# Weight remainders written in place in the ring, eight buffers for rounded halves

## What was changed

The remainder of a half is written over the raw half, in place in the ring (`ring_lo` is the ring's memory seen as fp32r), and `split_lo` is gone. `split_hi` has eight buffers in place of four, in the same amount of memory altogether. A slot of the ring is loaded again only when TensorE has used both its halves (`used`, `mixer_used`, `mix_done` in place of `lo`, `mixer_lo`, `pool_lo`). The other operations of ScalarE and VectorE move to later places between the units, gates and the rows after folds above all; the tanh of the next pass's first gate moves from the end of a pass to the start of the next, and TensorE's scatters of the previous output come one unit later.

```diff
@@ -57,7 +57,8 @@
 RING = 8
 BLK = 4 * 512
 HALF = BLK // 2
-SPLITS = 4
+SPLITS = 8
+HELD = 4
...
         split_hi = sb("split_hi", [P, SPLITS, HALF], F32R)
-        split_lo = sb("split_lo", [P, SPLITS, HALF], F32R)
         cat = sb("cat", [P, 4 * D], F32R)
+        ring_at = nc.sbuf_base
         ring = sb("ring", [P, RING, BLK])
+        ring_lo = nc.alloc_sbuf_tensor_at("ring_lo", [P, RING, BLK], F32R, offset=ring_at)
...
-                eng.wait_ge(mixer_lo, 2 * (b + 1 - (len(DIRECT_BLOCKS) if b > DIRECT0 else 0)))
+                eng.wait_ge(mixer_used, 2 * (b + 1 - (len(DIRECT_BLOCKS) if b > DIRECT0 else 0)))
 
         def raw_half(slot, half, n=HALF):
             return ring[:, slot, half * HALF:half * HALF + n]
+
+        def lo_half(slot, half, n=HALF):
+            return ring_lo[:, slot, half * HALF:half * HALF + n]
...
         def wait_released(eng, l, p, order, j, first=0):
 
-            u = units_before(order, j + 1)
-            if split_units(order, j) == 1:
-                wait_used(eng, l, p, first * PASS_UNITS + u)
-            else:
-                eng.wait_ge(moe[l]["lo"], unit_at(p, first * PASS_UNITS + u))
+            wait_used(eng, l, p, first * PASS_UNITS + units_before(order, j + 1))
...
-                        sp.wait_ge(pool_lo, 2 * (owner - POOL0 + 1))
+                        sp.wait_ge(mix_done, 2 * (owner - POOL0 + 1))
...
-                    sp.wait_ge(moe[l]["lo"], 2 * (j - HEAD_BLOCKS + 1))
+                    wait_used(sp, l, 0, 2 * (j - HEAD_BLOCKS + 1) - HEAD_UNITS)
...
-                split_to(min(j + 1, SPLITS))
+                split_to(min(j + 1, HELD))
...
-            def pool_split(u, last_pass=None):
+            def pool_split(u, last_pass):
                 if u % 2 == 0:
                     act.wait_ge(pool_in[u // 2], 16)
-                if u >= SPLITS:
-                    act.wait_ge(mix_done, 2 * (u // 2 - 1))
-                else:
-                    wait_used(act, 0, last_pass, units_before(LAST, 4 * len(LAST)) - SPLITS + u + 1)
+                wait_used(act, 0, last_pass, units_before(LAST, 4 * len(LAST)) - SPLITS + u + 1)
...
                     if not first_pass:
-                        split(p, 0, 4)
+                        split(p, 0, 1)
+                        act.wait_ge(m["misc_out"], p * 2 + 1)
+                        tanh(p, 0)
+                        split(p, 1, 7)
+                        wait_used(act, l, p, 0)
                         y_hi()
-                        split(p, 4, 12)
+                        split(p, 7, 14)
                         wait_used(act, l, p, 8)
                         act.wait_ge(m["scattered"], p * 4 - 2)
                         lower_rows(p, 0, "u")
...
-                    split(p, 12, 18)
+                    split(p, 14, 18)
                     turned(0)
                     act.wait_ge(m["misc_done"], p * 2 + 2)
                     copy(pickT[:], ps[:, BANK_P, 0:NT * P].rearrange("p (t s) -> p t s", t=NT)).then_inc(m["misc_out"], 1)
-                    split(p, 18, 20)
+                    split(p, 18, 21)
                     wait_used(act, l, p, 16)
                     lower_rows(p, 1, "g")
-                    split(p, 20, 22)
+                    split(p, 21, 23)
                     tanh(p, 1)
-                    split(p, 22, 24)
+                    split(p, 23, 26)
...
-                    split(p, 86, 87)
+                    split(p, 87, 88)
                     slot_weights(p + 1)
-                    split(p, 87, 88)
-                    act.wait_ge(m["misc_out"], p * 2 + 3)
-                    tanh(p, EPG)
...
-                    for u in range(SPLITS - 1):
+                    for u in range(SPLITS - 2):
                         pool_split(u, last_pass)
                 wait_used(act, l, last_pass, units_before(LAST, 4 * len(LAST)))
                 copy(y_last, ps[:, BANK_Y + 2:BANK_Y + 4, :].rearrange("p b n -> p (b n)")).then_inc(m["y_hi"], 1)
                 if l == 0:
+                    pool_split(SPLITS - 2, last_pass)
                     pool_split(SPLITS - 1, last_pass)
...
-                        low(split_lo[:, u % SPLITS, :], raw_half(moe_slot(l, j), h), split_hi[:, u % SPLITS, :]) \
+                        low(lo_half(moe_slot(l, j), h), raw_half(moe_slot(l, j), h), split_hi[:, u % SPLITS, :]) \
                             .then_inc(m["lo"], 1)
...
-                        split(p, 0, 1)
+                        split(p, 0, 2)
                         gate(p, 0)
-                        split(p, 1, 4)
+                        split(p, 2, 7)
                         y_lo(p - 1, 0)
-                        split(p, 4, 6)
                         y_lo(p - 1, 1)
-                        split(p, 6, 8)
+                        split(p, 7, 10)
                         add_y(p - 1, 0)
-                        split(p, 8, 11)
+                        split(p, 10, 13)
                         add_y(p - 1, 1)
-                        split(p, 11, 12)
+                        split(p, 13, 14)
                         add_y(p - 1, 2)
-                        split(p, 12, 13)
-                    times_up(0, 13)
-                    split(p, 13, 15)
+                    times_up(0, 14)
+                    split(p, 14, 17)
...
-                        return unit(u % SPLITS, k, n)
+                        return unit(u % SPLITS, moe_slot(l, j), h, k, n)
...
-                            if q == 0:
+                            if q == 1:
                                 scatter(p - 1, 1)
-                            if q == 1:
+                            if q == 2:
                                 scatter(p - 1, 2)
-                            if q == 4:
+                            if q == 5:
                                 scatter(p - 1, 3)
...
```

More of the change, by code:

```diff
@@ L799, in _ @@
                 last.then_inc(normed_hi, 1)
-                split_to(min(j + 1, SPLITS))
+                split_to(min(j + 1, HELD))
             for b in range(4):
                 norm(0, [(t, b, x_loaded[b], 32) for t in range(NT)])
-                split_to(SPLITS + b + 1)
+                split_to(HELD + b + 1)
             def gate_tanh(i):
@@ L1000, in split @@
                         copy(split_hi[:, u % SPLITS, :], raw_half(moe_slot(l, j), h)).then_inc(m["hi"], 1)
-                split(0, -8, -5)
+                split(0, -8, -4)
                 act.wait_ge(exp_in, 2 * l + 1)
@@ L1025, in moe_act @@
                 for i in range(8):
-                    if i == 7:
-                        act.wait_ge(gathered, 8 * l + 8)
-                        split(0, -5, -4)
                     act.wait_ge(gathered, 8 * l + max(2 if i < 4 else 4, i + 1))
@@ L1101, in one_pass @@
                         tanh(p, 0)
-                        split(p, 11, 12)
+                        split(p, 11, 14)
                         wait_used(act, l, p, 8)
                         lower_rows(p, 0, "u")
-                    split(p, 12, 18)
+                    split(p, 14, 18)
                     turned(0)
@@ L1108, in one_pass @@
                     copy(pickT[:], ps[:, BANK_P, 0:NT * P].rearrange("p (t s) -> p t s", t=NT)).then_inc(m["misc_out"], 1)
-                    split(p, 18, 20)
+                    split(p, 18, 21)
                     wait_used(act, l, p, 16)
                     lower_rows(p, 1, "g")
-                    split(p, 20, 22)
+                    split(p, 21, 23)
                     tanh(p, 1)
-                    split(p, 22, 24)
+                    split(p, 23, 26)
                     slots_hi(p, 2)
-                    split(p, 24, 34)
+                    split(p, 26, 36)
                     wait_used(act, l, p, 30)
                     lower_rows(p, 1, "u")
-                    split(p, 34, 40)
+                    split(p, 36, 40)
                     turned(1)
-                    split(p, 40, 42)
+                    split(p, 40, 43)
                     wait_used(act, l, p, 38)
                     lower_rows(p, 2, "g")
-                    split(p, 42, 44)
+                    split(p, 43, 45)
                     tanh(p, 2)
-                    split(p, 44, 46)
+                    split(p, 45, 48)
                     slots_hi(p, 3)
-                    split(p, 46, 56)
+                    split(p, 48, 58, LAST if last_pass else MID)
                     wait_used(act, l, p, 52)
@@ L1131, in one_pass @@
                     if last_pass:
-                        split(p, 56, 62, LAST)
+                        split(p, 58, 62, LAST)
                         turned(2)
-                        split(p, 62, 64, LAST)
+                        split(p, 62, 66, LAST)
                         wait_used(act, l, p, 60)
                         lower_rows(p, 3, "g")
-                        split(p, 64, 66, LAST)
+                        split(p, 66, 68, LAST)
                         tanh(p, 3)
-                        split(p, 66, 72, LAST)
+                        split(p, 68, 74, LAST)
```

(122 more changed lines are left out.)

## The program it belongs to

```python
def hier_moe(x, norm_w, wg, bg, we, be, w_gate, w_up, w_down):
    h = rms_norm(x, norm_w).reshape(-1, D)
    ...                                   # top-1 of 4 groups, then top-2 of its 4 experts
    y = jnp.zeros((T, D), jnp.float32)
    for e in range(N_EXPERTS):
        a = jax.nn.silu(h @ w_gate[e]) * (h @ w_up[e])
        y = y + combine[:, e:e + 1] * (a @ w_down[e]).astype(jnp.float32)
    return x + y.reshape(B, S, D).astype(x.dtype)

def reference(...):
    for l in range(DEPTH):                # DEPTH = 2
        # layer 0: attention and convolution between two projections; layer 1: pooling mixer
        x = even_layer(...) if l % 2 == 0 else odd_layer(...)
        x = hier_moe(x, ...)
    return x
```

## Baseline

| what | us |
|---|---|
| time, median of 3 runs | 1606.94 (1605.27 to 1608.39) |
| the profiled execution, its own time | 1608.32 |
| its span in the trace | 1606.4 |
| TensorE (PE) busy | 1512.7 (94%) |
| VectorE (DVE) busy | 1335.7 (83%) |
| ScalarE (ACT) busy | 1056.8 (66%) |
| remainder of a half, DVE L1229, x796 | 934.4, 1215 ns each |
| rounding of a half, ACT L756, x796 | 817.0, 1054 ns each |
| data moved | 471.55 MB, mean 294 GB/s |

### One profiled run, no edit

How to read it: one execution, slowest core, us unless ns; L and a number is a source line. 1 busy time by engine, 2 the same in 40 slices (tenths; PEclk the granted TensorE clock), 3 DMA queues, 4 the chain that set the end, 5 groups by cost and what they waited for, 6 DMA issues and landing times.

```text
span 1606.4 us, 20929 instructions
## 1 busy us (share of the span) xinstructions
PE 1512.7 (94%) x6750; PEld 1121.3 (70%) x6750; DVE 1335.7 (83%) x1741; ACT 1056.8 (66%) x1358; POOL 13.2 (1%) x23
## 2 busy tenths in 40 slices
PE   8999899998899999999999999899998999999998
PEld 8997794677666666766666667666666676666675
DVE  4898989666899889888889977789989888898996
ACT  5444342254878767767777775577867776787784
POOL 0000100000000000000000000000000000000000
PEclk9999999999899999999999999999999999999999
DMA  8964542443889989988989993289998998998994
GB/s 238 368 225 130 164 140 90 157 157 114 304 338 393 370 318 380 396 316 335 377 314 380 396 370 105 79 304 360 400 345 334 377 352 322 358 400 311 368 394 162
DMA packets 159756, 471.55 MB, mean 294 GB/s; under 512 B 20922, under 2 KB 40844, under 8 KB 159284
## 3 DMA queue, kind: packets, MB, share of 16 engines
q1 hardware_dynamic: 158148, 466.85, 77.6%
q10 hardware_dynamic: 1520, 3.59, 0.6%
HBM read 468.30 MB, written 4.21 MB: 294 GB/s over the span
## 4 chain that ended last, share of the span: by engine, by line
PE 57%; DVE 26%; issue 10%; ACT 5%; DMA 1%; SPq 0%; DVEq 0%; POOL 0%; ACTq 0%
DVE split_lo L1229 19%; PE ps L1993 10%; PE ps L1995 10%; PE ps L1994 10%; PE ps L2404 7%; PE ps L2370 4%; PE ps L2381 4%; ACT split_hi L756 3%; PE ps L2371 3%; PE ps L2074 3%; DVE x_sb L1752 1%; PE ps L2339 1%; PE ps L2300 1%; PE ps L1974 1%; ACT cat L756 1%
## 5 line engine op out<-in xcount | busy, mean ns | idle before, releaser
L1229 DVE TENSOR_TENSOR split_lo<-ring,split_hi 128x1024 fp32r<-128x1024 f32 x796 | 934.4, 1215 | 165.4 <-ACT split_hi L756 162.3
L756 ACT ACTIVATE split_hi<-ring 128x1024 fp32r<-128x1024 f32 x796 | 817.0, 1054 | 280.1 <-PE ps L1995 169.3
L2370 PE MATMUL ps<-split_hi,cat 128*128 128x512 f32 x1024 | 444.9, 434 | 59.2 <-DVE split_lo L1229 58.9
L2371 PE MATMUL ps<-split_lo,cat 128*128 128x512 f32 x1024 | 412.8, 403 | 0.0
L2370 PEld LDWEIGHTS ps<-split_hi,cat 128*128 128x128 f32 x1024 | 198.7, 194 | 203.8 <-DVE split_lo L1229 155.7
L1993 PE MATMUL ps<-split_hi,cat 128*128 128x512 f32 (+1 forms) x592 | 248.0, 419 | 8.2 <-DVE cat L1229 8.1
L1994 PE MATMUL ps<-split_lo,cat 128*128 128x512 f32 (+1 forms) x592 | 230.0, 388 | 0.0
L1995 PE MATMUL ps<-split_hi,cat 128*128 128x512 f32 (+1 forms) x592 | 229.9, 388 | 0.0
L2371 PEld LDWEIGHTS ps<-split_lo,cat 128*128 128x128 f32 x1024 | 199.3, 195 | 30.9
L1993 PEld LDWEIGHTS ps<-split_hi,cat 128*128 128x128 f32 x592 | 111.8, 189 | 53.2 <-issue 24.3
L1994 PEld LDWEIGHTS ps<-split_lo,cat 128*128 128x128 f32 x592 | 111.8, 189 | 27.8 <-issue 8.1
(11 more groups left out here) (237 smaller groups left out, 1153.4 us busy)
## 6 DMA issues: line engine op xcount, KB each, us to landing
ring<-in_w_gate SPq DMA_DIRECT2D x128, 1024.0 KB, 5.6
ring<-in_w_up SPq DMA_DIRECT2D x128, 1024.0 KB, 8.4
ring<-in_w_down SPq DMA_DIRECT2D x128, 1024.0 KB, 7.8
ring<-in_w_in_e SPq DMA_DIRECT2D x16, 1024.0 KB, 6.6
ring<-in_w_out_e SPq DMA_DIRECT2D x16, 1024.0 KB, 5.1
ring<-in_w_in_e SPq DMA_DIRECT2D x30, 512.0 KB, 4.9
ring<-in_pool_w_o SPq DMA_DIRECT2D x4, 1024.0 KB, 8.3
ring<-in_w_in_e SPq DMA_DIRECT2D x12, 256.0 KB, 6.0
```

Of the source, the lines that this page charges most:

```text
L756: return nc.scalar.activation(out, in_, ACT.Copy, scale=scale)
L1229: return tt(dst, full, hi.bitcast(F32), ALU.subtract)
L2370: mm(ps[:, bank, :], tokens, hi[:, k, :], start=q == 0 and k == 0, stop=False)
L2371: last = mm(ps[:, bank, :], tokens, lo[:, k, :], start=False, stop=q == 7 and k == 1)
```

## Measured

The kernel now needs 5.7% less time.

| kernel | median us | runs |
|---|---|---|
| before | 1606.11 | 4 (1602.58 to 1608.39) |
| changed | 1514.03 | 4 (1511.76 to 1514.60) |

The ratio is 0.9426, 95% interval 0.9406 to 0.9446: 92 us less. That is outside the range of the prediction (1550 to 1602) on the fast side.

The account below looks back on a forecast made before the run. TensorE was taken to set the expert passes' pace, its remaining idle time coming from a loop of shallow buffers. Gains of 33 and 5 us less 5 us for starved loads: 1606.9 - 38 + 5 = 1574 us, range 1550 to 1602.

Parts of the forecast that it names:

- the deeper buffers: Expert passes, TensorE's wait before gate and up products: doubling the lead of four halves returns 33 us of 58.9 us.
- the later places: Later folds, gates and y copies, expected to interrupt less: about 5 us gained.
- loads that start later: Ring blocks held until TensorE has used them, so loads are issued some halves later: 5 us lost to starved moments.
- the loop of buffers: VectorE waits 162.3 us for ScalarE, which waits 177.2 and 88.0 us for TensorE to free one of four buffers.
- 58.9 us: TensorE's idle time before gate and up products, waiting for VectorE's remainder; a bit over half was expected back.
- a busy share of 95%: Expert passes: TensorE sets the pace, about 95 us busy in every 100.
- 12 us of slack: VectorE, busy about 87 us in 100, can spend its 12 us of slack in 100 ahead of TensorE.

## Afterwards

### Why the prediction was wrong

**The sum, part by part.** The prediction gave 33 us to the deeper buffers, 5 us to the later places, and took off 5 us for loads that start later. Measured one after the other: in place and the later release alone, 1606.3 -> 1604.3 us (ratio 0.9997, interval 0.9981 to 1.0014, so nothing); eight buffers in place of four with the operations at their old places, -> 1566.86 us (37.4 us less); the operations at their new places, -> 1514.03 us (52.8 us less). The step that failed is the second term: moving the operations was sized at 5 us and is worth 53 with eight buffers.

**The main cause.** The lead is the number of weight halves (units) that VectorE has ready ahead of TensorE. The time was lost because this lead ran out in the stretches of gate and up products, and the gain came from a lead that lasts through it, which takes both eight buffers and places that let ScalarE fill them. Each part alone shows it: eight buffers with the old places give 37 of the 92 us; the new places with four buffers make the kernel 25 us slower (1629.6 us); both together give all of it. The parts don't add up: each is worth what the other lets it be.

The traces show the lead run out. This is TensorE before, in a stretch of gate and up products. A unit is four of these products, L2370, L2371, L2370, L2371 (start us, duration us):

```profile
623.42 0.39 PE L2370 MATMUL ps<-split_hi,cat 128*128 128x512 f32 x1
...
624.34 0.39 PE L2370 MATMUL ps<-split_hi,cat 128*128 128x512 f32 x1
...
626.83 0.39 PE L2371 MATMUL ps<-split_lo,cat 128*128 128x512 f32 x1
627.13 0.50 PE L2370 MATMUL ps<-split_hi,cat 128*128 128x512 f32 x1
627.47 0.40 PE L2371 MATMUL ps<-split_lo,cat 128*128 128x512 f32 x1
...
628.27 0.50 PE L2370 MATMUL ps<-split_hi,cat 128*128 128x512 f32 x1
...
629.41 0.51 PE L2370 MATMUL ps<-split_hi,cat 128*128 128x512 f32 x1
```

From 623.42 to 627.13 us four units pass, the first in 0.92 us (623.42, 624.34): the lead of four. Then a unit takes 1.14 us (627.13, 628.27, 629.41). That is VectorE's pace, as its own row of the same time says, nine remainders in 10.31 us:

```profile
624.72 10.31 DVE L1229 TENSOR_TENSOR split_lo<-ring,split_hi 128x1024 fp32r<-128x1024 f32 x9 [0.42 <-ACT split_hi L756]
```

In such a stretch TensorE is the faster engine, by 0.23 us a unit; it is the slower one in the down products, with six products that start 0.23 us apart for a unit and the raw ones besides, and there VectorE builds its lead. Between two down stretches stand 16 gate and up units, and in most such stretches TensorE's longest other work, turning the activations (2.2 us), comes only behind 14 of them. Up to there the pace takes 14 x 0.23 = 3.2 us of lead, and VectorE's gate (0.74 us), the next expert's token slots (1.2 to 1.3) and the product with "up" (0.67) take 2.0 to 2.6 us more, together some 5 to 6 us. Four units are 4 x 0.91 = 3.6 us, eight are 7.3 us (an estimate from these rows). In the changed kernel the same products go on at 0.91 us a unit:

```profile
629.19 0.39 PE L2361 MATMUL ps<-split_hi,cat 128*128 128x512 f32 x1
...
630.10 0.39 PE L2361 MATMUL ps<-split_hi,cat 128*128 128x512 f32 x1
...
631.01 0.39 PE L2361 MATMUL ps<-split_hi,cat 128*128 128x512 f32 x1
```

**Why the places matter so much.** With eight buffers and the old places ScalarE waited for TensorE 39.1 us ahead of row copies, 57.0 ahead of tanh and 121.4 ahead of turned activations, with roundings behind it in its order; with the new places 6.9, 41.3 and 113.9 us. The row copies' wait is what nearly went. A row copy that waits until TensorE has used unit 29 and stands right behind the rounding of unit 33 holds the lead at four (units 30 to 33), however many buffers there are; two units later in the order, behind unit 35, it may be six. But row copies are not all of it: with only the pass start at the old places their wait is as small (5.4 us) and 23.4 us are lost; the copies of a pass's output wait 27.1 us there, 16.8 in the changed kernel. How the effect divides among the operations is not shown. The prediction said that the loop of buffers limits the lead, which is right, but took the number of buffers for the lead. By the code, the order of the instructions is a second limit, and at these places it stood at the same four. Putting only the start of each pass back to the old places cost 23.4 of the 52.8 us (1537.4 us), so the effect is spread over the pass as well.

**Why the size was wrong.** The prediction took 58.9 us, TensorE's idle time before the gate and up products, as what there was to win, and a busy share of 95% as a sign that little was left. Both hide the wait. The slow units above have no idle time: their first product is written down as 0.50 us long instead of 0.39 and begins before the product ahead of it has ended (626.83 + 0.39 is later than 627.13). (The profile models the ends of products; their starts show the same delay, 1.14 us a unit in place of 0.91.) TensorE's busy time fell by 59 us (1512.7 -> 1453.5) with the same 6750 products. Most of that "busy" was waiting: gate and up products of 0.45 us or more, those of the clock's low stretches (below) left out, fell from 284 to 78, which at 0.23 us each is about 47 us (an estimate); the low stretches account for up to 15 more. The weight loads, which are short and aren't stretched so, carried the right row: they waited 155.7 us for VectorE, and 26.2 us after. Even the term that came out near its number did so by luck: with eight buffers and old places the idle row only went from 58.9 to 49.0 us, while the weight loads' wait fell from 155.7 to 98.2. The row of the window also says 88.13 us of VectorE in 100, where the prediction read about 87; its 12 us of slack are right. The Trainium skill, "Perfetto Trace Analysis", section "Identifying the Most-Contended Engine", says that the busy share of matmuls is a poor measure of how near a kernel is to its limit, and names the weight loads' busy share as a good one. This case's traces agree: that share was 70% before and 75% after, where the matmuls' was 94% and 96%.

**The clock.** Part of the gain may have come through TensorE's granted clock, which the prediction left out. In the passes before it stood at 0.50 (1.2 GHz) in nine stretches of 3.4 us, in the changed kernel's passes in none (1.00, 2.4 GHz). One of the nine, with the wait ahead of it (starts and durations, then the window's row):

```profile
670.11 0.50 PE L2370 MATMUL ps<-split_hi,cat 128*128 128x512 f32 x1 [0.78 <-DVE split_lo L1229]
...
674.42 0.63 PE L2370 MATMUL ps<-split_hi,cat 128*128 128x512 f32 x1
674.84 0.63 PE L2371 MATMUL ps<-split_lo,cat 128*128 128x512 f32 x1
```

```profile
673.00:676.40 3.40, 3.40 (x9) 2.60 (x9) 2.06 (x3) 1.55 (x3) 0.00 (x0) 0.50 1.02 405
```

Products start 0.42 to 0.43 us apart there in place of 0.23. Ahead of each of the nine, by 2.4 to 3.1 us, TensorE had ended a wait of 0.71 to 0.82 us for a remainder, so they belong to the waits that the change removes. At half speed nine such stretches cost at most 9 x 3.4 / 2 = 15 of the 92 us (an estimate). With eight buffers and the old places there were eleven, at most 19 of the 52.8 us that the places are worth, and with only the pass start at the old places three. So the clock may add to the effect of the places but can't be the whole of it; its share was not measured by itself.

**The step against.** Holding a ring block until TensorE has used it was feared to starve the loads. With that alone the kernel took 1604.3 us, and the passes moved 356 GB/s (358 before). Sixteen halves were enough. The time between the layers' passes is 137.2 to 140.0 us in all kernels with eight buffers and 132.2 to 133.3 in all with four, in place or not, so the later release doesn't make the extra 6.1 us; which part of the reordered pooling start does was not tried.

**What ends the gain.** The changed kernel's passes move 395 GB/s. With 110 us of TensorE's products left out they moved 406 GB/s, flat, and the kernel took 1479.9 us, only 34 us less. In its passes VectorE was busy 437.0 of 445.3 us. So a limit, of the transfers or of VectorE, lies some 13 us a layer below the changed kernel's pass time; which of the two ended the gain there was not separated. The Trainium skill, "DMA: Bandwidth & Descriptors", section "Where 436 GB/s comes from", gives a ceiling of 435 GB/s for the ports of a core; the traces stay below it, full slices of 10 us being 407 to 416 GB/s.

### What to carry to other kernels

Where two engines feed each other through buffers and each is the faster in some stretches, work out the lead for the longest stretch in which the consumer is faster (units x difference in pace, and the producer's other work), not from average busy shares. Then check both limits on the lead: the number of buffers, and every operation in the producer's order that waits for the consumer; they have to be raised together, and raising one alone can even cost time. For what TensorE may gain, compare the pitch of its products in different stretches and read the waits of its weight loads, since its idle row and its busy share leave out a good part.

### What the runs showed of the hardware

In the profile the recorded duration of a product at the head of a unit whose remainder came late grows, to 0.50 or 0.51 us from 0.39, often with no idle time noted before it. Where the granted clock stood at 0.50, products of the same size started 0.42 to 0.43 us apart and were recorded at 0.63 us; in the passes before such stretches stood behind waits of 0.71 to 0.82 us, but not behind every one: the changed kernel's passes have eleven waits of more than 0.6 us and no such stretch. And VectorE wrote its result over its own source operand, 128 x 1024 values, at the same 1209 to 1215 ns as into a buffer of its own, beside loads at 395 GB/s into other parts of the same ring.
